# Attention's small matmuls at eight places of a gate tile instead of nine

**Trace summary.** One profiled execution on the slowest core, in us unless ns is written; L12 is line 12 of the kernel. 1 busy time (PEld: TensorE's weight loads), 2 busy tenths in 40 slices (PEclk: granted clock), 3 DMA queues, 4 the chain that ended last, 5 costly groups with the idle time before them and its releaser, 6 DMA issues.

```text
span 3219.5 us, 50442 instructions
## 1 busy us (share of the span) xinstructions
PE 3056.6 (95%) x19117; PEld 2948.4 (92%) x19117; DVE 1417.9 (44%) x1729; ACT 833.4 (26%) x1692; POOL 1373.7 (43%) x1153
## 2 busy tenths in 40 slices
PE   6999999999999999999778999999999999899995
PEld 6999999999899999999758998898899899799995
DVE  6888988989711131000280234334434433500043
ACT  5111111111212232222241223223222222422332
POOL 2555655655433334333352433333233333244475
PEclk9999999999999999999899999999999999899998
DMA  5122222222132252222372211111111211432386
GB/s 163 50 68 61 63 58 62 64 55 70 64 101 91 89 174 83 66 71 66 107 259 89 67 42 47 54 48 49 52 49 43 59 46 46 161 92 88 107 301 216
DMA packets 171676, 284.86 MB, mean 88 GB/s; under 512 B 62008, under 2 KB 72504, under 8 KB 171576
## 3 DMA queue, kind: packets, MB, share of 16 engines
q1 hardware_dynamic: 127328, 222.48, 23.1%
q10 hardware_dynamic: 41912, 52.32, 4.5%
q0 software_dynamic: 2352, 8.88, 0.7%
HBM read 218.44 MB, written 67.15 MB: 89 GB/s over the span
## 4 chain that ended last, share of the span: by engine, by line
PE 66%; DVE 13%; issue 7%; POOL 5%; ACT 4%; DMA 3%; SPq 0%; ACTq 0%; DVEq 0%; POOLq 0%
PE z_even L514 11%; PE z_even L515 11%; PE z_even L517 11%; PE z_odd L514 10%; PE z_odd L515 10%; PE z_odd L517 10%; POOL w_lo L1021 3%; DVE aux L1316 2%; DMA work<-conv_scratch 2%; ACT work L939 1%; DVE work L1414 1%; POOL work L1130 1%; DVE work L1417 1%; DVE work L1420 1%; DVE work L1392 1%
## 5 line engine op out<-in xcount | busy, mean ns | idle before, releaser
L1021 POOL TENSOR_TENSOR w_lo<-w_raw,w_hi 128x512 fp32r<-128x512 f32 x528 | 693.9, 1320 | 1486.4 <-ACT w_hi L739 1485.7
L514 PE MATMUL z_even<-u_hi,w_hi 128*128 128x364 f32 (+1 forms) x2784 | 926.8, 333 | 88.0 <-POOL u_lo L1182 33.3
L514 PE MATMUL z_odd<-u_hi,w_hi 128*128 128x364 f32 (+1 forms) x2784 | 930.0, 334 | 22.5 <-POOL w_lo L1021 22.5
L515 PE MATMUL z_even<-u_lo,w_hi 128*128 128x364 f32 (+1 forms) x2784 | 923.1, 332 | 0.0
L515 PE MATMUL z_odd<-u_lo,w_hi 128*128 128x364 f32 (+1 forms) x2784 | 915.8, 329 | 0.0
L739 ACT ACTIVATE w_hi<-w_raw 128x512 fp32r<-128x512 f32 x528 | 331.2, 630 | 1743.3 <-PE z_even L517 867.5
L1316 DVE SCALAR_TENSOR_TENSOR aux<-work,cols,aux 128x1024 f32<-128x1024 f32 x480 | 618.8, 1289 | 62.6 <-DVE aux L1316 4.1
L517 PE MATMUL z_even<-u_hi,w_lo 128*128 128x364 f32 (+1 forms) x2784 | 636.8, 330 | 0.0
L517 PE MATMUL z_odd<-u_hi,w_lo 128*128 128x364 f32 (+1 forms) x2784 | 631.9, 328 | 0.0
L514 PEld LDWEIGHTS z_even<-u_hi,w_hi 128*128 128x128 f32 x2784 | 531.4, 191 | 105.7 <-issue 34.7
L514 PEld LDWEIGHTS z_odd<-u_hi,w_hi 128*128 128x128 f32 x2784 | 525.5, 189 | 57.0 <-issue 42.1
(11 more groups left out here) (145 smaller groups left out, 2070.5 us busy)
## 6 DMA issues: line engine op xcount, KB each, us to landing
w_raw<-in_w SPq DMA_DIRECT2D x528, 256.0 KB, 2.7
work<-in_x SPq DMA_DIRECT2D x32, 544.0 KB, 5.8
work<-branch_scratch SPq DMA_DIRECT2D x31, 544.0 KB, 5.3
conv_scratch<-work ACTq DMA_DIRECT2D x16, 544.0 KB, 2.8
work<-conv_scratch SPq DMA_DIRECT2D x16, 544.0 KB, 3.7
resid_scratch<-work ACTq DMA_DIRECT2D x16, 544.0 KB, 6.5
branch_scratch<-work ACTq DMA_DIRECT2D x16, 512.0 KB, 2.6
branch_scratch<-work POOLq DMA_DIRECT2D x15, 544.0 KB, 3.0
```

Of the source, the lines that this page charges most:

```text
L514: pe.matmul(o, w_hi[:, q, at:at + P], chunk(u_hi[:, k, :], c), start=(i == 0), stop=False)
L515: pe.matmul(o, w_hi[:, q, at:at + P], chunk(u_lo[:, k, :], c), start=False, stop=False)
L1021: pool.tensor_tensor(w_lo[:, q, :], w_raw[:, q, :], w_hi[:, q, :].bitcast(F32), ALU.subtract).then_inc(w_lo_ready, 1)
```

**Starting point.**

| what | value |
|---|---|
| runs | 3219.58, 3220.84, 3222.89 us |
| profiled execution | 3221.12 us, its span 3219.5 us, mean granted clock 0.98 |
| TensorE matmul busy | 3056.6 us, 95% of the span |
| TensorE weight loads busy | 2948.4 us, 92% |
| VectorE busy | 1417.9 us, 44% |
| ScalarE busy | 833.4 us, 26% |
| GpSimd busy | 1373.7 us, 43% |
| chain that ended last | TensorE 66%, VectorE 13%, issue 7%, GpSimd 5%, ScalarE 4%, DMA 3% |

**Task.**

```python
def sink_softmax(s, mask, sink):
    s = jnp.where(mask, s, -jnp.inf)
    m = jnp.maximum(jnp.max(s, axis=-1, keepdims=True), sink)
    p = jnp.exp(s - m)
    return p / (jnp.sum(p, axis=-1, keepdims=True) + jnp.exp(sink - m))
...
    z = u @ w_in_b[j]
    q, gate = jnp.split(z, 2, axis=-1)
    q = q.reshape(n, t, N_HEADS, HEAD_DIM)
    o = (attend(q, sinks[j]) * jax.nn.silu(gate)) @ w_out_b[j]
h = h + rms_norm(o, norm_post[layer])
```

**Change tried.** Turn 0 leaves step 6 and stands in front of score 3 behind step 7. Turn 1 with values 0, turn 2 with values 1, turn 3 with values 2, and values 3 (with the fifth turn in the fourth pair) each move from an even step to the odd one behind it: 8 to 9, 10 to 11, 12 to 13, 14 to 15. Step 15 is the tile's last. The sample scores, which stood in front of turn 2, stand behind values 1 now.

```diff
-                    elif k == 6:
+                    elif k == 7:
                         turn(g, jj, 0)
-                    elif k == 7:
                         scores(g, jj, 3)
-                    elif k == 8:
+                    elif k == 9:
                         turn(g, jj, 1)
                         values(g, jj, 0)
-                    elif k == 10:
+                    elif k == 11:
+                        turn(g, jj, 2)
+                        values(g, jj, 1)
                         if samples:
                             sample_scores(g)
-                        turn(g, jj, 2)
-                        values(g, jj, 1)
-                    elif k == 12:
+                    elif k == 13:
                         turn(g, jj, 3)
                         values(g, jj, 2)
-                    elif k == 14:
+                    elif k == 15:
                         values(g, jj, 3)
                         if samples:
                             turn(g, 4, 0)
```

**Outcome.** Change in run time: +0.17%.

The changed kernel takes 3227.3 us, the median of 17 runs, beside 3222.9 us of 17 runs of the kernel before on the same chips: the ratio is 1.0017, with a 95% interval of 1.001 to 1.0023, so 5.5 us slower (3.2 to 7.4); the medians lie 4.4 us apart. The prediction was 4.2 us slower.

What follows compares the result with a forecast made beforehand. TensorE, busy in 95% of the span, was taken to bound the kernel. Terms -4.3 + 8.5 = +4.2 us on the profiled 3221.12 gave 3225.3, set to 3225.0 against the median 3220.84; range 3221 to 3229.

Steps and rivals of the forecast that it cites:

- Turn 0 into score 3's place: Stretch up to score 3: two steps and the passage take 3.61 us, as before, so nothing gained.
- Turns 1 and 2: Ordinary pairs: one step later, both waits for VectorE's reading go, 0.50 + 0.92 = 1.4 us a pair.
- Values 3 behind the last step: Ordinary pair's end: bare copy delays next query tile, 1.15 + 0.69 + 0.25 us; pair net 0.36 us sooner.
- The sample pairs: Four sample pairs: later sample scores delay turn 3; sample values 2.4 us later, last group 1.9; 8.5 us lost in sum.
- The group's end: Behind the sample values: branch and slower query tile unchanged, 0 us, 1 us either way at each of three groups.
- The clock: Rival at group ends: clock falls to 1.2 GHz before sample values, 8 to 12 us, 3233 to 3237; chance 0.12.
- The pair's branch: Rival: inner branch lies bare, takes 4.0 us, tile some 2.3 us later twelve times, 3253; chance 0.03.
- The waits: Rival in the attention stretch: 13.6 us of waits gained, nothing in their place, 3207; chance 0.06.
- The sample chain: Rival in sample pairs: sample scores' chain hidden, sample values 1.0 us later instead of 2.1, 3220.5; chance 0.05.

Runs made afterwards that it cites:

- both covers back: Changed kernel with values 3 behind step 14 and sample scores in front of turn 2 again: 0.9933, 3203.08 beside 3223.54 us for the kernel before.

**Why the prediction was right.**

*Turn 0 into score 3's place: nothing gained.* Predicted 3.61 us for two steps and the passage, 3.60 in the rows after, and no change in the run with this edit alone. Confirmed.

*Turns 1 and 2.* Turn 1 was predicted 3.08 behind 1934.62 and stands 3.08 behind 1934.76; the two waits went. That VectorE's chain sets the moment is confirmed the other way round too: with the same places and the copy covered, a pair takes 58.83 us, 1.48 less than before, where the earlier trace rows gave 1.4.

*Values 3 behind the last step.* Predicted 1.15 + 0.69 + 0.25 from values 3 to the query tile; measured 1.14, 0.69 and 0.25. The net of an ordinary pair was predicted at 0.36 us gained; the pair from 1893.81 to 1953.68 takes 59.87 instead of 60.31, 0.44 less; the mean of the twelve pairs is 0.36, as predicted, 4.4 us in sum where 4.3 were. The run with values 3 alone and the one with a longer copy show the cause.

*The sample pairs.* Predicted 2.4 us in the first group, 5.75 from the sample scores to turn 3, and 3.39 from values 3 to the sample values. Measured 2.38, 5.75 and 3.40. Over the four groups 8.5 were predicted and 9.0 measured. The runs split them: the order of the sample scores 4.45 (the changed kernel beside the run with the order undone), values 3 four times 1.49, less 1.42 for the wait of turn 1 in three groups. The run with the order alone shows a larger sum, 7.2, because turn 2 waits there as well. One size was off: for the last group 1.9 was predicted and 2.34 measured. That tile took only 37.17 us before, without a wait of turn 1, so there the change had nothing to gain; the prediction had taken the same gain for all four.

*The group's end.* Taken as unchanged, with 1 us either way. It was not. From the sample values to the next query tile it took 5.97, 7.02 and 5.69 us in the first three groups instead of 7.11, 5.69 and 6.90, and the group's branch makes these differences to within 0.1 us (3.64, 4.78 and 3.37 instead of 4.86, 3.37 and 4.65). They go both ways and come to 1.0 us less in sum, so this part is scatter. The last group is different: its branch takes 0.07 us, and its end is 1.08 us shorter in each of the four runs with values 3 behind step 15 (3.88) than in each of the five others (4.96). There the next tile waits for VectorE, and VectorE's two operations in front of its copies took, before and after:

```profile
2767.97 3.56 DVE L1372 TENSOR_TENSOR u_lo<-work,u_hi 128x1088 fp32r<-128x1088 f32 x2
```

```profile
2772.96 2.48 DVE L1371 TENSOR_TENSOR u_lo<-work,u_hi 128x1088 fp32r<-128x1088 f32 x2
```

The prediction did not have this 1.08 us. Before, an operation of GpSimd (2768.88 to 2770.39) ran beside VectorE's; after, it had ended at 2772.03. In all nine runs the second of the two takes 2.4 us with GpSimd's beside it and 1.28 without. That GpSimd's operation is the cause was not tested by itself.

*The sum.* The tiles give -4.4 + 9.0 = 4.6 us where 4.2 were predicted, and the mechanism stands on these rows. That the whole time, 5.5 or 4.4 us slower, lies as near is in part luck: in the two profiles the groups' ends take 2.1 us less in sum, the tiles behind them 0.3 more, and the rest of the program, where nothing was changed, 3.1 more.

*The rivals.* The clock stayed at 1.00 up to the sample values and through them to the branch (2017.58 to 2019.10, 1.52 us, 1.50 before), so it did not fall sooner. The pair's branch kept its 0.22 us. The waits did not go for nothing. The sample chain was not hidden: turn 3 waited 1.31, 1.05, 1.05 and 0.81 us.

What the prediction did not say is how cheaply the gain was to be had. It priced values 3 at the tile's end, and did not ask what they would cost one step earlier. There they cost nothing, although a single step lies between values 2 and them: with both covers back, VectorE's reading of turn 3 (its second operation runs from 1943.36 to 1944.05) is done in that step, 0.08 us before values 3 start.

**What to carry to other kernels.**

When work is moved later to stop a wait, list what stood behind it and covered its consumer; here moving four of five blocks gained 16 us, 22 with the sample scores left in front, and moving the fifth as well gave it all back. An engine's order makes unrelated work a dependency: the sample scores delayed a transpose of other data because VectorE handles both in turn. Where a label names one releaser of several, lengthen the suspected one and see whether the wait grows with it; here the named one had ended 0.01 us ahead of the tile, and the tile did not need it.

**What the runs showed of the hardware.**

Merging two small blocks into one place saves nothing: from a transpose block to the scores it is 0.53 us (1933.16 to 1933.69 in the profile after), 0.18 more than the 0.35 from a transpose block to a k step before (1931.54 to 1931.89), and that is as much as leaving and entering the stream of k steps once more cost (the stretch up to score 3 takes 3.60 us, 3.61 before).

Where it goes back to the next group, the group's branch took 3.4 to 4.9 us before and 3.4 to 4.8 after. With the slower tile behind it (25.3 to 26.6 us), it is part of the scatter of the whole kernel's time that the ordinary pairs, equal to 0.1 us, do not have.

Beside an operation of GpSimd, one of VectorE took 2.4 us where it takes 1.28 alone, and GpSimd's took 1.51 instead of 1.27, as told of the last group's end.
